# One gather per expert pick in place of two, with the accumulation 4 picks behind the dot instead of 16

### Which function is being tuned?

```python
def peer(xn, w_query, sub_keys, u_tab, v_tab):
    q = (xn @ w_query).reshape(B, S, PEER_HEADS, PEER_KEY_DIM)
    ...
    experts = ia * PEER_N_KEYS + ib            # from top-16 of each side and of their sums
    gates = jax.nn.softmax(sc, axis=-1).astype(xn.dtype)
    ...
        u = jnp.take(u_tab, et, axis=0)
        h = jax.nn.gelu(jnp.einsum('td,tkd->tk', xt, u), approximate=False)
        v = jnp.take(v_tab, et, axis=0)
        return jnp.einsum('tk,tkd->td', gt * h, v)

for l in range(DEPTH):
    ...
    h = h + merged @ w_out[l]
    h = h + peer(rms_norm(h, norm_ffn_g[l]), peer_w_query[l], peer_sub_keys[l], peer_u[l], peer_v[l])
return rms_norm(h, final_norm_g)
```

### What does the change do?

- The two tables are joined on the host into one of 8 KB a row, `u` beside `v`. One gather per pick fetches both rows.
- One ring of 8 slots of 8 KB a partition replaces the two rings. A slot is free again when the accumulation of its pick is done.
- The accumulation runs 4 picks behind the dot. Gelu takes 4 dots at a time.
- GpSimd reads the indices directly from `ids`, without the staged copies. The loops over picks are written out on all three engines.
- The work of the mixer and the routing keeps its places, counted in picks, except that in steps 1 and 2 the norm of the block just finished comes after 4 picks of the new step instead of 16.

```diff
-UNIT = 8
-UNITS = PICKS // UNIT
-LAG = 2
+GROUP = 4
+GROUPS = PICKS // GROUP
+TOTAL = STEPS * PICKS
 RING = 8
-TURNS = UNIT // RING
+LAG = 4
...
-        staged = sb("staged", [P, 2, 2, UNIT], I32)
-        u_ring = sb("u_ring", [P, RING, DM])
-        v_ring = sb("v_ring", [P, RING, DM])
+        uv_ring = sb("uv_ring", [P, RING, 2, DM])
...
-            with pool.Fori(LAG // 2 + 1, all_units // 2) as pair:
-                pool.wait_ge(routed, pair + R_HEADS)
-                pool.nop(nofuse=True)
-                for s in range(2):
-                    stage(0, pair * 2 + s, s, pair * 4 + (LAG - 4 + 2 * s + 1))
-                    stage(1, pair * 2 + (s - LAG), s, pair * 4 + (LAG - 4 + 2 * s + 2))
-                    for i in range(UNIT):
-                        gather(0, s, i, pair * (2 * TURNS) + (s * TURNS + i // RING))
-                        gather(1, s, i, pair * (2 * TURNS) + ((s - LAG) * TURNS + i // RING))
...
+            for n in range(TOTAL):
+                if n % TOPK == 0:
+                    pool.wait_ge(ids_ready, n // TOPK + 1 if n < R_PICKS else n // R_PICKS + R_HEADS)
+                if n == RING - WSLOTS:
+                    pool.wait_ge(w_used, EARLY[-1] + 1)
+                if n >= RING:
+                    pool.wait_ge(v_used, n - RING + 1)
                 pool.indirect_dma_start(
+                    out=uv_ring[:, n % RING, :, :].rearrange("p t d -> p (t d)"), out_offset=None, in_=peer_uv,
+                    in_offset=bass.IndirectOffsetOnAxis(ap=ids[:, n:n + 1], axis=0),
+                ).then_inc(uv_landed[n % RING], 16)
...
+                for g in range(e * GROUPS + first, e * GROUPS + last):
+                    c0 = g % GROUPS * GROUP
+                    act.wait_ge(u_used, (g + 1) * GROUP)
+                    act.activation(acts[:, c0:c0 + GROUP], dots[:, c0:c0 + GROUP], ACT.Gelu).then_inc(gelu_done, 1)
...
                 take_query(d, 0)
-                gelus(e, 12, 13)
+                gelus(e, 24, 26)
                 take_sides(d, 0)
                 take_query(d, 1)
                 for c in range(2, ROUTES):
                     take_query(d, c)
                     take_sides(d, c - 1)
                 take_sides(d, ROUTES - 1)
-                gelus(e, 13, 14)
+                gelus(e, 26, 28)
                 gate_exps(d, 0)
...
+            def u_pick(n):
+
+                vec.wait_ge(uv_landed[n % RING], 16 * (n // RING + 1))
+                vec.scalar_tensor_tensor(out=junk[:, :], in0=xf[n // PICKS % BLOCKS][:, :], scalar=1.0,
+                                         in1=uv_ring[:, n % RING, 0, :], op0=ALU.mult, op1=ALU.mult,
+                                         accum_out=dots[:, n % PICKS:n % PICKS + 1]).then_inc(u_used, 1)
+
+            def v_pick(n):
+
+                e, c = divmod(n, PICKS)
+                if n % GROUP == 0:
+                    cols = slice(c, c + GROUP)
+                    vec.wait_ge(gelu_done, n // GROUP + 1)
+                    vec.tensor_tensor(coef[:, cols], acts[:, cols], gates[e % BLOCKS][:, cols], ALU.mult)\
+                        .then_inc(coef_ready, 1)
+                    vec.wait_ge(coef_ready, n // GROUP + 1)
+                if n > 0:
+                    vec.wait_ge(v_used, n)
+                hb = h[e % BLOCKS]
+                vec.scalar_tensor_tensor(out=hb[:, :], in0=uv_ring[:, n % RING, 1, :], scalar=coef[:, c:c + 1],
                                          in1=hb[:, :], op0=ALU.mult, op1=ALU.add).then_inc(v_used, 1)
...
+            def picks(e, first, last):
+
+                for n in range(e * PICKS + first, e * PICKS + last):
+                    if n < TOTAL:
+                        if n > 0:
+                            vec.wait_ge(u_used, n)
+                        u_pick(n)
+                    if n >= LAG:
+                        v_pick(n - LAG)
+                vec.wait_ge(u_used, min(n + 1, TOTAL))
+                if n >= LAG:
+                    vec.wait_ge(v_used, n - LAG + 1)
...
-                units(e, 0, 2)
+                picks(e, 0, LAG)
                 norm_begin(h[b])
                 vec.wait_ge(mix_in, 16 * 2)
                 norm_end(h[b], xf[b], gain_mix, xm_ready)
-                units(e, 2, 3)
+                picks(e, LAG, 24)
                 side_top(e, 2)
```

More of the change, by code:

```diff
@@ L115, in build @@
 def build(nc, x, positions, norm_mix_g, w_in, attn_sinks, gmlp_ln_g, gmlp_ln_b, w_spatial, b_spatial,
-          w_attn_branch, w_gmlp_branch, w_out, norm_ffn_g, peer_w_query, peer_sub_keys, peer_u, peer_v,
+          w_attn_branch, w_gmlp_branch, w_out, norm_ffn_g, peer_w_query, peer_sub_keys, peer_uv,
           final_norm_g, out):
-    u_rows = peer_u.rearrange("l e d -> (l e) d")
-    v_rows = peer_v.rearrange("l e d -> (l e) d")
     with ExitStack() as ctx:
@@ L191, in early_buf @@
         def early_buf(i):
-            return v_ring[:, 2 * i:2 * i + 2, :].rearrange("p r (k n) -> p (r k) n", n=BANK)
+            return uv_ring[:, RING - 1 - i, :, :].rearrange("p r (k n) -> p (r k) n", n=BANK)
         def att_psum(b):
@@ L247, in build @@
         gate_exp = sem("gate_exp")
[L248 to L251, removed]
+        ids_ready = sem("ids_ready")
+        uv_landed = [sem(f"uv_landed{s}") for s in range(RING)]
         u_used = sem("u_used")
@@ L352, in _ @@
             pool.memset(mask[0:CH, 1, CH:P], MASKED).then_inc(consts, 1)
[L354 to L365, removed]
-                    pool.nop(nofuse=True)
-                pool.indirect_dma_start(
-                    out=ring[:, i % RING, :], out_offset=None, in_=table,
-                    in_offset=bass.IndirectOffsetOnAxis(ap=staged[:, which, parity, i:i + 1], axis=0),
-                ).then_inc(landed[i % RING], 16)
@@ L399, in _ @@
[L399 to L402, removed]
+            for n in range(TOTAL):
[5 more added lines that the diff above has]
+                    pool.wait_ge(v_used, n - RING + 1)
+                pool.indirect_dma_start(
+                    out=uv_ring[:, n % RING, :, :].rearrange("p t d -> p (t d)"), out_offset=None, in_=peer_uv,
+                    in_offset=bass.IndirectOffsetOnAxis(ap=ids[:, n:n + 1], axis=0),
+                ).then_inc(uv_landed[n % RING], 16)
@@ L796, in _ @@
                     take_gates(1, (GA0, GA1, GB0, GB1))
-                    gelus(0, 0, 2)
+                    gelus(0, 0, 4)
                     gate_exps(0, 1)
-                    gelus(0, 2, 3)
+                    gelus(0, 4, 6)
                     root()
                     take_qkT(1)
-                    gelus(0, 3, 5)
+                    gelus(0, 6, 10)
                     gate_exps(0, 2)
-                    gelus(0, 5, 7)
+                    gelus(0, 10, 14)
                     exps(1)
-                    gelus(0, 7, 8)
+                    gelus(0, 14, 16)
                 else:
-                    gelus(e, 0, 2)
+                    gelus(e, 0, 1)
                     root()
@@ L812, in _ @@
                     take_kv(d)
-                    gelus(e, 2, 4)
+                    gelus(e, 1, 8)
                     gate_exps(e, 2)
@@ L816, in _ @@
                     take_z(d, ZV)
-                    gelus(e, 4, 6)
+                    gelus(e, 8, 12)
                     gate_exps(e, 3)
@@ L823, in _ @@
                         take_w_spT(d)
-                    gelus(e, 6, 7)
+                    gelus(e, 12, 14)
                     root()
                     exps(d)
-                    gelus(e, 7, 8)
+                    gelus(e, 14, 16)
                 take_probsT(d)
-                gelus(e, 8, 9)
+                gelus(e, 16, 18)
                 take_spatT(d)
-                gelus(e, 9, 10)
+                gelus(e, 18, 20)
                 take_attnT(d)
-                gelus(e, 10, 11)
+                gelus(e, 20, 22)
                 if d == 1:
@@ L836, in _ @@
                 take_mergedT(d)
-                gelus(e, 11, 12)
+                gelus(e, 22, 24)
                 if d % BLOCKS == 0:
@@ L849, in _ @@
                 take_sides(d, ROUTES - 1)
-                gelus(e, 13, 14)
+                gelus(e, 26, 28)
                 gate_exps(d, 0)
-                gelus(e, 14, 16)
+                gelus(e, 28, 32)
                 gate_exps(d, 1)
             e = STEPS - 1
-            gelus(e, 0, 5)
+            gelus(e, 0, 10)
             gate_exps(e, 2)
-            gelus(e, 5, 9)
+            gelus(e, 10, 18)
             gate_exps(e, 3)
-            gelus(e, 9, 12)
+            gelus(e, 18, 24)
             root()
-            gelus(e, 12, UNITS)
+            gelus(e, 24, GROUPS)
             root()
@@ L1051, in experts @@
                 vec.tensor_scalar(ids[:, d * PICKS + picks.start:d * PICKS + picks.stop], key_ab[:, 2, picks],
-                                  float(l * NE), None, ALU.add).then_inc(routed, 1)
+                                  float(l * NE), None, ALU.add).then_inc(ids_ready, 1)
             def gate(d, r):
@@ L1061, in gate @@
```

(86 more changed lines are left out.)

### What does the profiler show before the change?

How to read it: one execution, slowest core, us unless ns; L and a number is a source line. 1 busy time by engine, 2 the same in 40 slices (tenths; PEclk the granted TensorE clock), 3 DMA queues, 4 the chain that set the end, 5 groups by cost and what they waited for, 6 DMA issues and landing times.

```text
span 1963.3 us, 13934 instructions
## 1 busy us (share of the span) xinstructions
PE 624.7 (32%) x2380; PEld 402.1 (20%) x2380; DVE 1607.2 (82%) x2874; ACT 217.0 (11%) x377; POOL 1270.2 (65%) x1163
## 2 busy tenths in 40 slices
PE   7999300335510551334540242535550000000000
PEld 3556200213510220212440121322450000000000
DVE  3118899979869989988859989998949998988887
ACT  2211100101000110201000110200110000000000
POOL 0004777777646785777636777577737677777775
PEclk9999655567755675676775576766675555555555
DMA  9889998899988999999988999999978788988997
GB/s 338 297 269 328 404 363 283 323 398 381 394 313 291 348 401 405 405 370 395 394 298 292 322 401 403 404 355 404 393 299 300 281 318 317 324 314 301 345 340 258
DMA packets 240039, 675.97 MB, mean 344 GB/s; under 512 B 20208, under 2 KB 62192, under 8 KB 239984
## 3 DMA queue, kind: packets, MB, share of 16 engines
q0 software_dynamic: 147456, 536.94, 73.4%
q1 hardware_dynamic: 92528, 138.44, 19.9%
HBM read 674.25 MB, written 1.05 MB: 344 GB/s over the span
## 4 chain that ended last, share of the span: by engine, by line
issue 35%; DMA 20%; DVE 20%; PE 13%; POOL 9%; ACT 1%; DVEq 1%; POOLq 0%; SPq 0%; ACTq 0%
DMA w_ring<-in_peer_w_query 11%; PE ps L421 7%; DVE junk L1073 5%; DMA v_ring<-in_peer_v,staged 5%; POOL v_ring L367 5%; POOL u_ring L367 4%; DVE h L1089 4%; PE ps L558 3%; PE ps L511 2%; DMA u_ring<-in_peer_u,staged 2%; DMA w_ring<-in_w_in 1%; DVE one_hot L1038 1%; DVE one_hot L1045 1%; DVE key_ab L1048 1%; DVE pair_i L1006 1%
## 5 line engine op out<-in xcount | busy, mean ns | idle before, releaser
L367 POOL DMA_INDIRECT u_ring<-in_peer_u,staged x512 | 612.3, 1196 | 340.4 <-DVE junk L1073 165.9
L1089 DVE SCALAR_TENSOR_TENSOR h<-v_ring,coef,h 128x1024 f32<-128x1024 f32 x512 | 661.5, 1292 | 38.8 <-DMA v_ring<-in_peer_v,staged 36.0
L367 POOL DMA_INDIRECT v_ring<-in_peer_v,staged x512 | 583.3, 1139 | 161.4 <-issue 150.8
L1073 DVE SCALAR_TENSOR_TENSOR junk<-xf,u_ring 128x1024 f32<-128x1024 f32 x512 | 627.7, 1226 | 34.1 <-DMA u_ring<-in_peer_u,staged 24.8
L421 PE MATMUL ps<-w_ring,xT 128*128 128x512 f32 (+1 forms) x608 | 289.2, 637 | 206.2 <-ACT sig L676 86.8
L421 PEld LDWEIGHTS ps<-w_ring,xT 128*128 128x128 f32 x608 | 126.5, 212 | 362.5 <-issue 158.7
L356 POOL COPY staged<-ids 128x8 int32 (+1 forms) x128 | 73.2, 572 | 176.7 <-DVE ids L1051 159.9
L558 PE MATMUL ps<-xT,w_ring 128*128 128x128 f32 x1024 | 155.9, 327 | 95.3 <-DMA w_ring<-in_peer_w_query 92.0
L558 PEld LDWEIGHTS ps<-xT,w_ring 128*128 128x128 f32 x1024 | 152.0, 241 | 99.6 <-DMA w_ring<-in_peer_w_query 91.3
L750 ACT ACT_TABLE_LOAD x46 | 59.0, 1283 | 727.6 <-DVE junk L1073 727.4
L427 PE MATMUL ps<-ident,xf 128*128 128x128 f32 x64 | 13.9, 390 | 244.1 <-DVE xf L899 243.9
(11 more groups left out here) (139 smaller groups left out, 719.2 us busy)
## 6 DMA issues: line engine op xcount, KB each, us to landing
w_ring<-in_w_in SPq DMA_DIRECT2D x52, 1024.0 KB, 12.5
w_ring<-in_peer_w_query SPq DMA_DIRECT2D x32, 1024.0 KB, 26.7
w_ring<-in_w_out SPq DMA_DIRECT2D x16, 1024.0 KB, 11.9
w_ring<-in_w_gmlp_branch SPq DMA_DIRECT2D x8, 1024.0 KB, 13.6
w_ring<-in_w_attn_branch SPq DMA_DIRECT2D x8, 1024.0 KB, 21.7
u_ring<-in_peer_u,staged POOLq DMA_INDIRECT x512, 6.7
v_ring<-in_peer_v,staged POOLq DMA_INDIRECT x512, 6.7
w_ring<-in_w_in SPq DMA_DIRECT2D x8, 512.0 KB, 5.9
```

Of the source, the lines that this page charges most:

```text
L367: pool.indirect_dma_start(out=ring[:, i % RING, :], out_offset=None, in_=table, in_offset=bass.IndirectOffsetOnAxis(ap=staged[:, which, pa ...
L1073: vec.scalar_tensor_tensor(out=junk[:, :], in0=xf[e % BLOCKS][:, :], scalar=1.0, in1=u_ring[:, i % RING, :], op0=ALU.mult, op1=ALU.mult, a ...
L1089: vec.scalar_tensor_tensor(out=hb[:, :], in0=v_ring[:, i % RING, :], scalar=coef[:, bass.ds(vw * UNIT + i, 1)], in1=hb[:, :], op0=ALU.mult ...
```

### How fast was the old version?

| what | value |
|---|---|
| device time, median of 3 runs | 1965.09 us (1958.56 to 1967.99) |
| span of the profiled execution | 1963.3 us |
| VectorE busy, of the span | 1607.2 us, 82% |
| GpSimd busy | 1270.2 us, 65% |
| TensorE busy | 624.7 us, 32% |
| ScalarE busy | 217.0 us, 11% |
| gathers: packets, bytes, share of the 16 DMA engines' span | 147456, 536.94 MB, 73.4% |
| other transfers: the same | 92528, 138.44 MB, 19.9% |
| moved in all | 344 GB/s over the span |
| moved from 850 to 900 us (picks and weights) | 403 GB/s, VectorE busy 40.48 of 50 us |
| moved from 1700 to 1850 us (mostly picks) | 325 GB/s, VectorE busy 129.23 of 150 us |

### What was predicted before the run?

VectorE was taken to set the pace from 230 us on, with only its idle time to win: 1965 - 35 (rows) - 15 (transitions) - 5 (loops, copies) = 1910 us, between 1840 and 1985 us.

### What happened to the run time?

Run time went up by 3.9%.

The new kernel takes 2038.76 us (median of 4 runs, 2032.83 to 2050.84) against 1965.62 us for the kernel before: a ratio of 1.039, 95% interval 1.035 to 1.044. It is slower. The forecast was 1910 us.

What follows compares the result with a forecast made beforehand.

Steps and rivals of the forecast that it cites:

- VectorE sets the pace and its work stays: From 230 us on, VectorE's dot and accumulation take 1226 and 1292 ns a pick, and none of that work is removed.
- GpSimd out of the race, so 35 us of waits for rows are saved: Half as many gathers relieve GpSimd; of 60.8 us of VectorE waits for gathered rows, 35 us go, with 4 picks ahead.
- New waits for Gelu 60 us, waits for gates and projections 75 us less: Over three transitions VectorE waits 60 us more for Gelu on in-order ScalarE, but 75 us less for gates and projections.
- the three places that were named: VectorE would stop at pick 108, for some us at pick 100 (first query), and at pick 8 (projections).
- the 15 us net: Gain at the transitions: 75 us saved on gates and projections against 60 us of new waits for Gelu.
- Loops and staged copies are worth 5 us: Writing out the loops and dropping the staged copies was claimed to save about 5 us.
- The strongest way to slower: Short lag and shallower ring: three stops 25 us above estimate, 10 us won elsewhere, about 2025 us; slower had chance 0.17.

### Why was the prediction wrong?

The main cause of the loss is that rows are asked for only 4 picks ahead instead of 8. A joint slot of 8 KB is held from the gather until the accumulation, 4 picks after the dot, so only 4 of 8 slots can be in flight, while two rings of 4 KB slots in the same memory had 8 of each. VectorE's waits for rows went from 60.8 to 147.0 us, and that rise of 86 us is more than the 73 us by which the kernel got slower (1965.62 to 2038.76 us); 19.8 us of it is one wait at the start that has another cause, told below. It was shown from both sides: the kernel before, limited to 4 picks ahead and otherwise unchanged, took 2089.3 us instead of 1961.27 us; the new kernel's schedule with two rings that ask 8 ahead took 1986.06 us instead of 2038.76 us. The latter run also fetches u and v rows by separate gathers. The new kernel with its ring kept but two such gathers for each slot took 2079.27 us, so at like gathers the deeper lookahead is worth 93 us. With two gathers a pick the lookahead also serves GpSimd, which needs about 3.0 us for the two against 2.34 us of VectorE work; how much of the 93 and of the 128 us that is, no run separates. With joint gathers GpSimd has time to spare, and there one slot fewer, 3 picks ahead, took 2251.38 us.

Point by point:

- "VectorE sets the pace and its work stays": right. Busy 1607.2 us before, 1605.8 us after.
- "GpSimd out of the race, so 35 us of waits for rows are saved": this is the step that failed, in sign. The waits for rows rose by 86 us. Half as many gathers did cut GpSimd from 1270.2 to 740.6 us, and the joint gather is worth 41 us against two gathers into the same slots. But I saw that only 4 picks are fetched ahead and took it for a smaller gain, without setting the time a row needs against the time it has. The page of the kernel before gave both: 6.7 us from issue to landing, and 2.5 us of VectorE work a pick. Where picks follow each other without other work, dots are 2.34 us apart. A u row of the kernel before then has 8 x 2.34 - 1.2 = 17.5 us, as its slot is free after the dot; a joint row has 4 x 2.34 - 2.4 = 7.0 us, as its slot is free only after the accumulation. The new median of 8.6 us is over that. In one stretch beside weights the way from a freed slot to the dot on its next row took 10.6 us, and each pick 3.25 us instead of 2.34.
- The Trainium skill ("DMA: Bandwidth & Descriptors", in "Anatomy of one DMA") fits one DMA issued from GpSimd as about 2.0 us plus its bytes at 436 GB/s. For this 1 MB that makes an estimate of 4.4 us, which would fit into 7.0 us without a wait. The trace does not agree: 8.6 us in the median and 5.6 us at the least, with weights and up to 3 other gathers on the same 16 engines. The measurement decides.
- "New waits for Gelu 60 us, waits for gates and projections 75 us less": the mechanism was right and the sizes near. The waits for Gelu rose by 70 us, and at the three places that were named, picks 100, 108 and 8, they came to 8.5, 37.6 and 13.7 us, 59.8 us in all. The queries took ScalarE 58.9, 56.9 and 68.2 us from the first to the last of a step before, and 47.1, 32.5 and 44.3 us after, so that stretch did end sooner. The waits for the gates fell by 74 us; but the waits for the projections' products (46.9 us, before 44.1 us) did not fall, though the mixer starts 12 picks earlier. So the 15 us net became nothing.
- The waits for Gelu looked no worse than that only because rows were late. In the run with two rings, 8 picks ahead, the same order on ScalarE gave 154.2 us of waits for Gelu, and the kernel was 25 us behind the one before; two Gelus moved earlier brought it to 1948.51 us, 0.65% ahead of it. So the lag of 4 picks behind ScalarE's order is a second cost, which the first had in part covered.
- At the start, half of the joint ring still holds early weights. GpSimd holds the fifth gather back for 23.0 us until they are used, and the dot waits 19.8 us for it. With u rows in a ring of their own the dots did not wait there, but the first Gelu stood behind the four gate projections for 27.8 us, and with that Gelu moved ahead the first v row was waited for 18.1 us. So all three kernels with a lag of 4 stop there for 18 to 28 us, under different names; the kernel before, whose first accumulation is due 16 picks after the dot, has no such stop. That is a cost of the short lag, and the prediction had no term for it.
- "Loops and staged copies are worth 5 us": no run isolates it. VectorE's waits for instructions of its own, 22.5 us before, are gone in the new kernel and at 0.5 us in the two-ring runs, all without loops, while the old kernel asked 4 picks ahead, which keeps the loops, has 18.9 us; so this term was likely more than 5 us. The run with two rings and two Gelus moved leaves 13 us in all for the short lag, the code without loops and the missing copies together.

The strongest way to slower that was named, about 2025 us, had both halves of it (the short lag, and a shallower ring), but put the cost into stops behind ScalarE, 25 us each at three transitions above the estimated 60 us. Those stops came to 59.8 us and not to 135; the cost lies in 138 waits for rows, all but one under 4 us. That its time lies near the measured one is luck, and its terms do not give it either: 1965 + 75 - 10 is 2030 us, and 2015 us if the 15 us net are kept.

### What carries over to other kernels?

Count a ring by what can be in flight: slots minus those held between landing and last use. When two streams with different times of last use are joined into one slot, the earlier one's memory is held for the later one's sake. Multiply the lookahead by the consumer's pace and take off the time until the consumer frees the slot (2.4 us in the joint ring here, 1.2 us in a ring of its own). Set that against the issue-to-landing time in the busiest stretch, before counting what fewer and larger transfers save.

### What did the runs show of the hardware?

- A gather of 8 KB a partition (1 MB) landed in 8.6 us in the median, one of 4 KB in 6.3 to 6.4 us with the same ring: twice the bytes for 1.4 times the time.
- Joint gathers took the 16 DMA engines 1365 us for 536.9 MB, single ones 1433 us, about 5% more. One GpSimd issue took 1444 ns in the mean, instead of 1196 and 1139 ns for the two of a pick.
- Landing times follow what is in flight: in the kernel before 6.7 us with 8 picks ahead, 6.2 us with 4; in the new one 8.6 us with 4 and 7.2 us with 3.
